# A two-layer decoder step on one core: the last branch chunk, the last output rows and one weight unit shared among engines, keys turned by VectorE and stored in small rows

## The chip, the cores and the metric

The kernel runs on one core of a Trainium2 chip. The core has a matrix engine (TensorE, PE), three other compute engines (VectorE or DVE, ScalarE or ACT, GpSimd or POOL) and SyncE (SP), which here issues nearly all DMAs. Every engine works through its own list of instructions in order; semaphores tie the lists together. The metric is the device time of one execution in microseconds (us), the median of several runs.

## What is computed

One step of a decoder with two layers, for 256 prompt tokens and 8 x 8 sample tokens (320 columns in all), model width 1024. Per layer, every block adds to x and begins with an RMS norm:

```
x = x + 0.5 * SwiGLU_1(rms(x))
h = rms(x); z = h @ w_in          # q, k, v of three dilated head groups and of a sink-GQA mixer, two gate logits
x = x + ( sigmoid(g_A) * (A @ w_branch_a) + sigmoid(g_B) * (B @ w_branch_b) ) @ w_out
x = x + 0.5 * SwiGLU_2(rms(x))
```

A and B are windowed attentions over the new tokens and, for the sample tokens, over cached keys and values. After the second layer a last RMS norm gives y. Outputs are y and the new key/value windows of every group, for prompt and sample: the old rows moved up, and the new keys and values, which must be stored token by token (row = token, columns = head features). Everything is float32.

## The kernel before

**Products in three passes.** Activations lie transposed: features on 128 partitions, 320 tokens in the columns. To keep float32 accuracy at the fast rate, weights and activations are each split into a rounded high part and a rest, and a 128x128 tile is three matmuls of 320 columns (`product`, L652 to L654): high x high, high weight x activation rest, weight rest x high. Weights come in units, mostly of 8 tiles (128x1024): SP loads a unit into `raw` (a ring of 4), ACT rounds it into `whi` (`round_unit`, L1044), DVE subtracts into `wlo` (`rest_unit`, L1268), PE uses both (rings of 4). SP loads unit n into `raw` once `wlo` of unit n - 4 is done; ACT rounds unit n once PE has finished unit n - 4.

**Stages of a layer.** Feed-forward part 1, the mixer, feed-forward part 2. The mixer runs 40 units of `w_in` (PE unit u, with scores, transposes and values of the attention between units, an order written out in `BEATS` and `TILES` and expanded by `mixer_steps`), 8 units of `w_branch` (6 tiles each), 8 units of `w_out`.

**Keys and values (step "R").** Unit u gives 128 columns of q, k, v or a gate. For each of the 7 key and 7 value chunks per layer, PE transposes the chunk in the middle of unit u + 3 (`token_rows`, L943 to L950; a key chunk takes three transposes, or two where `skips_first_rows` holds, which are the chunks of groups 0 and 3) into a PSUM bank; ACT copies it out (a key chunk into `kst`, a ring of 3, L1144 and L1145). SP stores it eleven loads behind its unit (`store_kv`, L565 and L571): for a key chunk one DMA for the prompt rows and one for the sample rows, each run 512 B long.

**Branches and w_out.** For each of 8 chunks m, PE multiplies both branches, DVE multiplies the two results by the gates (ma, mb: L1476, L1477), POOL adds them (L1604), ACT rounds the sum into mhi (L1227), POOL subtracts into mlo (L1607). In its loop ACT rounds weight unit 44 + m of the mixer just before mhi m. The first two w_out units run together: six of the eight chunks k for each, then k = 6 and k = 7 for both, each behind a wait for mlo k. Unit m writes bank 5 + m % 2 and waits until DVE has added unit m - 2 into x (`add_to_x`, L1292).

**Start.** The first four weight units come in halves; DVE forms the rests of halves (L1496), a sum of squares (tree, L1513), then the rest of unit 4 (L1268), then the reciprocal root (L1288) that the first feed-forward outputs need. POOL has nothing to do until 23 us.

**End.** After the last product DVE adds into x, ACT squares (L1073), PE sums with the other squares (L1031), ACT takes the root, DVE inverts and builds a diagonal (L1527), PE spreads it (L1035, two passes over 320 columns), DVE multiplies the 8 chunks of x in four instructions (L1535) and SP stores each part (L639).

## Time and profile before

| | |
|---|---|
| median of 3 runs | 1458.62 us (1458.22 to 1459.1) |
| profiled execution, its own time | 1459.63 us |
| its span, first to last instruction | 1457.8 us |
| mean granted TensorE clock | 0.997 of full speed |
| PE busy | 1445.3 us |
| DVE / ACT / POOL busy | 792.7 / 667.8 / 349.1 us |
| DMA moved | 349.78 MB, 240 GB/s |

The busy times overlap. The engine whose busy time nearly fills the span is the one whose instructions cost time; for the others it matters when they are done, and who waits for them.

### The profile page before, as it was taken

Reading aid. Unit: us, or ns where it says so; the run is one execution under the profiler, and the core shown is the slowest. Engines: PE = TensorE matmul, PEld = TensorE weight load, DVE = VectorE, ACT = ScalarE, POOL = GpSimd, SP = SyncE. Lnnn points to the kernel's source line nnn. Section 1 sums busy time; section 2 is a strip of 40 time slices with the busy share of each in tenths; the row PEclk is TensorE's granted clock in tenths of the full one; section 3 lists DMA queues with packets and bytes.
Section 4 is the critical chain, followed back from the end, with each engine's and each line's share of the span. In section 5 each row is a group of like instructions: output and inputs, shape, how many; then the busy total and the mean of one; then the engine's idle time right before and its main releaser. Section 6 shows DMA issues by size and latency. Waiting matters only on the chain.

```text
span 1457.8 us, 30750 instructions
## 1 busy us (share of the span) xinstructions
PE 1445.3 (99%) x11290; PEld 1410.5 (97%) x11290; DVE 792.7 (54%) x1266; ACT 667.8 (46%) x1107; POOL 349.1 (24%) x349
## 2 busy tenths in 40 slices
PE   9999999999999999999999999999999999999997
PEld 9999999999889999999999999999998899999997
DVE  6555445855445755554455554477555476555443
ACT  6444344454554544434444443445545445444442
POOL 1322112212115232221032221132121163222200
PEclk9999999999999999999999999999999999999998
DMA  9985566898764788546778846659877558884563
GB/s 321 348 290 181 166 202 202 315 346 292 264 216 148 262 322 305 169 143 199 235 300 305 285 146 181 202 200 342 292 265 294 171 191 288 314 283 144 162 195 110
DMA packets 94977, 349.78 MB, mean 240 GB/s; under 512 B 12336, under 2 KB 23984, under 8 KB 92208
## 3 DMA queue, kind: packets, MB, share of 16 engines
q1 hardware_dynamic: 94752, 348.64, 70.5%
q8 instruction: 54, 0.88, 0.2%
q14 instruction: 27, 0.22, 0.0%
q10 hardware_dynamic: 144, 0.03, 0.0%
HBM read 343.51 MB, written 94.37 MB: 300 GB/s over the span
## 4 chain that ended last, share of the span: by engine, by line
PE 94%; POOL 2%; DVE 1%; issue 1%; ACT 1%; DMA 1%; SPq 0%; DVEq 0%; ACTq 0%; POOLq 0%
PE ps L652 29%; PE ps L654 28%; PE ps L653 28%; PE ps L902 2%; PE ps L916 2%; POOL ma L1604 1%; PE ps L756 1%; PE ps L841 1%; POOL mlo L1607 0%; PE ps L804 0%; PE ps L766 0%; PE ps L831 0%; ACT whi L1044 0%; DMA x<-in_x 0%; PE ps L809 0%
## 5 line engine op out<-in xcount | busy, mean ns | idle before, releaser
L1268 DVE TENSOR_TENSOR wlo<-raw,whi 128x1024 fp32r<-128x1024 f32 (+2 forms) x412 | 482.9, 1172 | 385.2 <-ACT whi L1044 384.7
L652 PE MATMUL ps<-xhi,whi 128*128 128x320 f32 x2048 | 640.1, 313 | 0.8 <-DVE gate_s L1308 0.4
L654 PE MATMUL ps<-xhi,wlo 128*128 128x320 f32 x2048 | 632.8, 309 | 0.0
L653 PE MATMUL ps<-xlo,whi 128*128 128x320 f32 x2048 | 632.7, 309 | 0.0
L1044 ACT ACTIVATE whi<-raw 128x1024 fp32r<-128x1024 f32 (+2 forms) x412 | 395.7, 963 | 303.6 <-PE ps L654 300.7
L652 PEld LDWEIGHTS ps<-xhi,whi 128*128 128x128 f32 x2048 | 384.5, 188 | 9.9 <-issue 8.5
L653 PEld LDWEIGHTS ps<-xlo,whi 128*128 128x128 f32 x2048 | 384.7, 188 | 0.5
L654 PEld LDWEIGHTS ps<-xhi,wlo 128*128 128x128 f32 x2048 | 384.5, 188 | 0.0
L652 PE MATMUL ps<-act_hi,whi 128*128 128x320 f32 x704 | 217.5, 309 | 0.0
L653 PE MATMUL ps<-act_lo,whi 128*128 128x320 f32 x704 | 217.5, 309 | 0.0
L654 PE MATMUL ps<-act_hi,wlo 128*128 128x320 f32 x704 | 217.5, 309 | 0.0
L1560 POOL TENSOR_TENSOR up_s<-gate_s,up_s 128x320 f32<-128x320 f32 x88 | 86.1, 978 | 390.1 <-DVE up_s L1308 366.9
L652 PEld LDWEIGHTS ps<-act_hi,whi 128*128 128x128 f32 x704 | 132.2, 188 | 0.0
L653 PEld LDWEIGHTS ps<-act_lo,whi 128*128 128x128 f32 x704 | 132.2, 188 | 0.0
L654 PEld LDWEIGHTS ps<-act_hi,wlo 128*128 128x128 f32 x704 | 132.2, 188 | 0.0
L1553 POOL TENSOR_TENSOR ssq<-ssq,sq 128x320 f32<-128x320 f32 x47 | 47.6, 1012 | 302.3 <-ACT sq L1066 242.0
L1086 ACT ACTIVATE gate_s<-gate_s 128x320 f32<-128x320 f32 x88 | 41.4, 471 | 160.0 <-DVE gate_s L1308 160.0
L1564 POOL TENSOR_TENSOR act_lo<-up_s,act_hi 128x320 f32 x88 | 87.4, 994 | 69.1 <-ACT act_hi L1095 69.1
L1132 ACT ACTIVATE zs<-ps 128x320 f32<-128x320 f32 x80 | 35.0, 438 | 130.8 <-PE ps L654 130.8
L1599 POOL TENSOR_TENSOR t<-zs,rinv 128x320 f32<-128x320 f32 x46 | 43.2, 939 | 210.8 <-ACT zs L1132 210.8
L1308 DVE TENSOR_TENSOR gate_s<-ps,rinv 128x320 f32<-128x320 f32 x88 | 43.2, 491 | 81.6 <-PE ps L654 81.5
L1095 ACT ACTIVATE act_hi<-up_s 128x320 f32 (+1 forms) x88 | 41.6, 473 | 67.6 <-POOL up_s L1560 67.6
(155 smaller groups left out, 1178.0 us busy)
## 6 DMA issues: line engine op xcount, KB each, us to landing
out_new_a_sample<-in_cache_a SPq DMA_DIRECT2D x128, 510.0 KB, 5.3
raw<-in_ffn_gate SPq DMA_DIRECT2D x87, 512.0 KB, 3.7
raw<-in_ffn_up SPq DMA_DIRECT2D x87, 512.0 KB, 4.7
raw<-in_w_in SPq DMA_DIRECT2D x80, 512.0 KB, 4.8
kvc<-in_kcache SPq DMA_DIRECT2D x52, 512.0 KB, 6.5
kvc<-in_vcache SPq DMA_DIRECT2D x52, 512.0 KB, 5.7
raw<-in_ffn_down SPq DMA_DIRECT2D x64, 384.0 KB, 3.2
raw<-in_ffn_down SPq DMA_DIRECT2D x64, 320.0 KB, 3.0
```

The lines of the kernel that those rows point to most:

```text
L652: pe.matmul(out, w0, hi, start=first, stop=False)
L653: pe.matmul(out, w0, lo, start=False, stop=False)
L654: return pe.matmul(out, w1, hi, start=False, stop=last)
L1044: nc.scalar.activation(whi[:, (base + s) % RING, 0:tiles * P], raw[:, (base + s) % RAW, 0:tiles * P], ACT.Copy).then_inc(whi_done, 1)
L1086: nc.scalar.activation(gate_s[:, s // 2, :], gate_s[:, s // 2, :], ACT.Silu)\
L1095: nc.scalar.activation(dst, up_s[:, s // 2, :], ACT.Copy).then_inc(acthi_done, 1)
L1268: nc.vector.tensor_tensor(wlo[:, (base + s) % RING, 0:tiles * P], raw[:, (base + s) % RAW, 0:tiles * P], whi[:, (base + s) % RING, 0:tiles ...
L1308: nc.vector.tensor_tensor((gate_s, up_s)[s % 2][:, s // 2, :], ps[:, s, 0:TOK], rinv[:, :], ALU.mult).then_inc(taken, 1)
L1553: nc.gpsimd.tensor_tensor(ssq[:, :], ssq[:, :], sq[:, slot, :], ALU.add).then_inc(ssq_done, 1)
L1560: nc.gpsimd.tensor_tensor(up_s[:, q, :], gate_s[:, q, :], up_s[:, q, :], ALU.mult)\
L1564: nc.gpsimd.tensor_tensor(chunk(act_lo, j), up_s[:, q, :], chunk(act_hi, j).bitcast(F32), ALU.subtract).then_inc(actlo_done, 1)
L1599: nc.gpsimd.tensor_tensor(t1[:, n % T1, :], zs[:, n % 2, :], by[:, :], ALU.mult).then_inc(t1_done, 1)
```

## The change

- **Keys on DVE.** A key chunk is no longer transposed by PE and copied by ACT. Two units behind its own, DVE turns it within blocks of 32x32 (`transpose`, step "D") into `kst`, now a ring of 7. Because only blocks are turned, 32 features of a token lie together, so SP stores runs of 128 B, in twelve DMAs per chunk (4 for the prompt, 8 for the sample), and it does so at loads 42, 44, ... 54 of the mixer (the `w_branch` and `w_out` loads). SP's wait for all key stores at the end of the mixer stays where it was.
- **Last branch chunk.** For m = 7 DVE adds and subtracts in place of POOL.
- **Third bank.** w_out uses banks 5, 6, 2 in turn and waits for the add of unit m - 3.
- **Weight unit 4.** Its rest is formed by POOL's first instruction; DVE waits for it after the first feed-forward output, and then reports it.
- **End.** PE runs 3 and 6 idle products (128x128, `ones` by `ones`) around the last sum of squares; DVE copies the spread values to SBUF and multiplies 6 chunks of x, POOL the last two, each stored by its own DMA.

```diff
-YPARTS = ((0, 3), (3, 5), (5, 7), (7, 8))
+YPARTS = ((0, 3), (3, 5), (5, 6))
+YPOOL = (6, 7)
+WARM_END = (3, 6)
-KST = 3
+KST = 7
+KEYS_LATER = 2
+BLK = 32
+KEY_STORES = (42, 44, 46, 48, 50, 52, 54)
-BK_WO = 5
+BK_WO = (5, 6, 2)
...
         steps.append(("U", u))
+        if u - KEYS_LATER in K_UNITS:
+            steps.append(("D", u - KEYS_LATER))
...
                 if kind == "k":
                     nk = K_UNITS.index(KV_UNITS[n])
+                    sp.wait_ge(kturn_done, L * 7 + nk + 1)
+                    src, done = kst[:, nk % KST, :].rearrange("p (t f) -> p t f", f=BLK), kst_out[nk % KST]
+                    t0 = P // BLK if skips_first_rows(KV_UNITS[n]) else 0
+                    dst = prompt.rearrange("l n (t p) v h d -> l p (n t) v (h d)", p=BLK)
+                    for q in range(P // BLK):
+                        rows, f0 = slice(BLK * q, BLK * (q + 1)), heads + BLK * q
+                        to = dst[at(L), :, :, kv, f0:f0 + BLK].rearrange("l p t f -> (l p) t f")
+                        sp.dma_start(to, src[rows, t0:SEQ // BLK, :]).then_inc(done, 16)
+                        for half in range(2):
+                            to = sample[at(L), 4 * half:4 * half + 4, :, kv, f0:f0 + BLK].rearrange(
+                                "l b t f -> (l b) t f")
+                            sp.dma_start(to, src[rows, SEQ // BLK + half, :]).then_inc(done, 16)
+                    return
...
                     for n, u in enumerate(KV_UNITS):
-                        if u + ROWS_LATER + 8 == v:
+                        if COLS[u][0] == "v" and u + ROWS_LATER + 8 == v:
+                            store_kv(L, n)
+                        elif COLS[u][0] == "k" and KEY_STORES[K_UNITS.index(u)] == v:
                             store_kv(L, n)
...
                 def token_rows(u):
-                    if COLS[u][0] == "k":
-                        src = qk[:, qk_slot(*COLS[u]), :]
-                        pe.wait_ge(rope_done, L * 17 + QK_UNITS.index(u) + 1)
...
                     if m >= 2:
-                        pe.wait_ge(taken, L * NR + R_WO + m + RING - 1)
+                        if m >= 3:
+                            pe.wait_ge(taken, L * NR + R_WO + m + RING - 2)
                         w_out(m, range(KD)).then_inc(unit_used, 1)
...
+            for _ in range(WARM_END[0]):
+                pe.matmul(ps[:, 0, 0:P], ones[:, :], ones[:, :], start=True, stop=True)
             pe.wait_ge(sq_done, (last + 1) * KD)
...
+            for _ in range(WARM_END[1]):
+                pe.matmul(ps[:, 0, 0:P], ones[:, :], ones[:, :], start=True, stop=True)
             pe.wait_ge(diag_done, 1)
...
                     early = first and L == 0 and f == 0
-                    if early:
-                        rest_unit(L, U_GU[f] + 4, i, 4, 0, tiles[0])
                     if first:
                         invert(L * 3 + 2 * f)
...
-                        if not (early and s == 0):
+                        if early and s == 0:
+                            dve.wait_ge(lo4_done, 1)
+                            dve.sem_inc(wlo_done, 1)
+                        else:
                             rest_unit(L, U_GU[f] + 4, i, 4, s, tiles[s])
...
+                    elif kind == "D":
+                        nk = K_UNITS.index(n)
+                        dve.wait_ge(rope_done, L * 17 + QK_UNITS.index(n) + 1)
+                        t0 = P if skips_first_rows(n) else 0
+                        nc.vector.transpose(kst[:, nk % KST, t0:TOK], qk[:, qk_slot(*COLS[n]), t0:TOK])\
+                            .then_inc(kturn_done, 1)
...
+                    if m == KD - 1:
+                        dve.wait_ge(taken, L * NR + R_BR + m + RING + 1)
+                        nc.vector.tensor_tensor(ma[:, m % 2, :], ma[:, m % 2, :], mb[:, m % 2, :], ALU.add)\
+                            .then_inc(last_mab, 1)
+                        dve.wait_ge(mhi_done, (L + 1) * KD)
+                        nc.vector.tensor_tensor(mlo[:, m, :], ma[:, m % 2, :], mhi[:, m, :].bitcast(F32), ALU.subtract)\
+                            .then_inc(last_mlo, 1)
                     rest_unit(L, U_BR + 4, 0, 0, m, BR_TILES if m < 4 else UT)
...
             dve.wait_ge(xhi_done, (3 * DEPTH + 1) * KD)
+            nc.vector.tensor_copy(rms[:, :], ps[:, BK_S, 0:TOK]).then_inc(spread_sb, 1)
...
+            pool.wait_ge(whi_done, RAW + 1)
+            nc.gpsimd.tensor_tensor(wlo[:, 0, :], raw[:, 0, :], whi[:, 0, :].bitcast(F32), ALU.subtract)\
+                .then_inc(lo4_done, 1)
             for L in range(DEPTH):
                 ffn_pool(L, 0)
                 mixer_pool(L)
                 ffn_pool(L, 1)
+            pool.wait_ge(spread_sb, 1)
+            pool.wait_ge(xhi_done, (3 * DEPTH + 1) * KD)
+            for m in YPOOL:
+                nc.gpsimd.tensor_tensor(x[:, m, :], xg[:, m, :], rms[:, :], ALU.mult).then_inc(y_pool, 1)
```

## Rows read from the trace of the kernel before

**Rows 1.** The page, busy time, share of the span, instructions of each engine.

```profile
PE 1445.3 (99%) x11290; PEld 1410.5 (97%) x11290; DVE 792.7 (54%) x1266; ACT 667.8 (46%) x1107; POOL 349.1 (24%) x349
```

**Rows 2.** Timeline of PE (start, us, engine, line) in a unit with three key transposes.

```profile
279.35 0.31 PE L654 MATMUL ps<-xhi,wlo 128*128 128x320 f32 x1
279.50 0.27 PE L943 MATMUL ps<-const,qk 128*128 128x128 f32 x1
279.61 0.27 PE L944 MATMUL ps<-const,qk 128*128 128x128 f32 x1
...
279.98 0.30 PE L653 MATMUL ps<-xlo,whi 128*128 128x320 f32 x1
```

**Rows 3.** Groups of DVE (busy, mean ns | idle before), and busy time by stretch.

```profile
L1358 DVE STREAM_SHUFFLE sq<-zs 128x320 f32<-128x320 f32 x34 | 17.8, 523 | 0.2
...
277.00:284.00 7.00, 7.00 (x94) 6.68 (x96) 6.86 (x13) 4.13 (x7) 3.17 (x2) 1.00 0.62 191
```

**Rows 4.** Timeline of ACT, DVE and PE at the start.

```profile
16.76 1.04 ACT L1044 ACTIVATE whi<-raw 128x1024 fp32r<-128x1024 f32 x1
...
17.98 1.28 DVE L1496 TENSOR_TENSOR wlo<-raw,whi 128x512 fp32r<-128x512 f32 x2
...
20.31 2.14 DVE L1288 RECIPROCAL rinv<-rms 128x320 f32<-128x320 f32 x1
...
23.04 0.41 PE L652 MATMUL ps<-xhi,whi 128*128 128x320 f32 x1 [0.39 <-DVE gate_s L1308]
```

**Rows 5.** Timeline of DVE and POOL, alone and against each other.

```profile
4.84 1.01 DVE L1283 SCALAR_TENSOR_TENSOR xlo<-x,gains,xhi 128x320 fp32r<-128x320 f32 x2 [3.44 <-ACT xhi L1245]
...
459.52 0.88 POOL L1604 TENSOR_TENSOR ma<-ma,mb 128x320 f32<-128x320 f32 x1
...
474.48 1.11 POOL L1553 TENSOR_TENSOR ssq<-ssq,sq 128x320 f32<-128x320 f32 x1 [2.53 <-ACT sq L1066]
...
474.77 1.17 DVE L1283 SCALAR_TENSOR_TENSOR xlo<-x,gains,xhi 128x320 fp32r<-128x320 f32 x1
```

**Rows 6.** Timeline of ACT and PE in w_out, and a wait of PE (total, times, longest).

```profile
466.86 1.05 ACT L1044 ACTIVATE whi<-raw 128x1024 fp32r<-128x1024 f32 x1
...
471.71 0.42 PE L652 MATMUL ps<-mhi,whi 128*128 128x320 f32 x1 [0.25 <-POOL mlo L1607]
...
PE ps L652 <- DVE x L1292: 0.5, 2, 0.2
```

**Rows 7.** SP's queue: timeline, issue ns (min/median/max), DMA groups (KB each, landing), queue.

```profile
305.36 1.34 SPq L571 DMA_DIRECT2D out_new_a_sample<-vnew  x2
...
441.87 0.33 SPq L500 DMA_DIRECT2D raw<-in_w_branch  x1
...
475.03 0.35 SPq L500 DMA_DIRECT2D raw<-in_ffn_gate  x1
...
L565 SPq DMA_DIRECT2D out_new_a_prompt<-kst x12: 432/459/944, 285.8 to 1052.0; - x12
...
raw<-in_w_out SPq DMA_DIRECT2D x16, 512.0 KB, 3.6
...
gains<-in_gains ACTq DMA_DIRECT2D x1, 28.0 KB, 2.9
...
q10 hardware_dynamic: 144, 0.03, 0.0%
```

**Rows 8.** The end: a stretch's busy time and clock, chain, timeline, issue ns.

```profile
245.94 0.54 PE ps L659 x2
...
1449.00:1450.00 1.00, 0.00 (x0) 0.00 (x0) 0.66 (x2) 0.19 (x1) 0.00 (x0) 0.59 0.00 0
...
1450.04 1.45 PE ps L1035 x2
...
1451.56 3.01 DVE L1535 TENSOR_TENSOR x<-wide,ps 128x960 f32<-128x960 f32 x4 [1.58 <-PE ps L1035]
...
L639 SPq DMA_DIRECT2D out_y<-x x4: 332/350/558, 1452.7 to 1454.6; - x4
```

More of the change, by code:

```diff
@@ L72 @@
 K_UNITS = [u for u in KV_UNITS if COLS[u][0] == "k"]
+V_UNITS = [u for u in KV_UNITS if COLS[u][0] == "v"]
 QK_UNITS = [u for u, c in enumerate(COLS) if c[0] in "qk"]
@@ L298, in build @@
             vnb = sb("vnb", [HALF, 2, P], F32, att)
-            kst = sb("kst", [P, KST, 3 * P], F32, att)
+            kst = sb("kst", [P, KST, TOK], F32, att)
             e = sb("e", [P, 2 * NBK * P], F32, att)
@@ L393, in build @@
         mab_done = sem("mab_done")
+        last_mab = sem("last_mab")
+        last_mlo = sem("last_mlo")
+        lo4_done = sem("lo4_done")
+        y_pool = sem("y_pool")
+        spread_sb = sem("spread_sb")
         mhi_done = sem("mhi_done")
@@ L545, in store_kv @@
                 heads = P * c
[L546 removed]
+                prompt, sample = a[f"new_{name}_prompt"], a[f"new_{name}_sample"]
+                w = sample.shape[2]
+                sample = sample[:, :, w - NT:w, :, :, :].rearrange("l b t v h d -> l b t v (h d)")
                 if kind == "k":
                     nk = K_UNITS.index(KV_UNITS[n])
[L549 to L553 removed]
+                    sp.wait_ge(kturn_done, L * 7 + nk + 1)
[11 more added lines that the diff above has]
+                    return
@@ L554, in store_kv @@
+                sp.wait_ge(kvtok_done, L * 7 + V_UNITS.index(KV_UNITS[n]) + 1)
+                cols = slice(v_slot(g, c) * P, (v_slot(g, c) + 1) * P)
+                src = vtok[:, :, cols]
+                if g < NG:
                     if g == 0:
                         src = vtok[P // 2:P, :, cols]
-                    parts = [(slice(4 * half, 4 * half + 4), new_rows(g, c)[:, half, :]) for half in range(2)]
-                t0 = 0 if g in (1, 2) else 1
-                dst = a[f"new_{name}_prompt"]
@@ L559, in store_kv @@
-                if kind == "v" and g < NG:
-                    t0 = 0
-                    dst = dst.rearrange("l n (p t) v h d -> l p (n t) v (h d)", t=2)
-                else:
-                    dst = dst.rearrange("l n (t p) v h d -> l p (n t) v (h d)", p=P)
-                dst = dst[at(L), :, :, kv, heads:heads + P].rearrange("l p t f -> (l p) t f")
-                sp.dma_start(dst, src[:, t0:2, :]).then_inc(done, 16)
-                dst = a[f"new_{name}_sample"]
-                w = dst.shape[2]
@@ L568, in store_kv @@
-                dst = dst[:, :, w - NT:w, :, :, :].rearrange("l b t v h d -> l b t v (h d)")
-                for batches, new in parts:
-                    to = dst[at(L), batches, :, kv, heads:heads + P].rearrange("l b t f -> (l b) t f")
-                    sp.dma_start(to, new).then_inc(done, 16)
+                    dst = prompt.rearrange("l n (p t) v h d -> l p (n t) v (h d)", t=2)
+                else:
+                    src = vtok[:, 1:2, cols]
+                    dst = prompt.rearrange("l n (t p) v h d -> l p (n t) v (h d)", p=P)
@@ L573, in mixer_loads @@
+                sp.dma_start(dst[at(L), :, :, kv, heads:heads + P].rearrange("l p t f -> (l p) t f"), src)\
+                    .then_inc(v_out, 16)
+                for half in range(2):
+                    to = sample[at(L), 4 * half:4 * half + 4, :, kv, heads:heads + P].rearrange("l b t f -> (l b) t f")
+                    sp.dma_start(to, new_rows(g, c)[:, half, :]).then_inc(v_out, 16)
             def mixer_loads(L):
@@ L992, in w_out @@
                     for k in ks:
-                        mm = product(ps[:, BK_WO + m % 2, 0:TOK], m % RING, k, mhi[:, k, :], mlo[:, k, :],
+                        mm = product(ps[:, BK_WO[m % 3], 0:TOK], m % RING, k, mhi[:, k, :], mlo[:, k, :],
                                      k == 0, k == KD - 1)
@@ L1600, in mixer_pool @@
                 norm = L * 3 + 2
-                for m in range(KD):
+                for m in range(KD - 1):
                     pool.wait_ge(taken, L * NR + R_BR + m + RING + 1)
```

87 lines of the change are left out of this document (37 added, 50 removed).

## The prediction

> All times are in microseconds (us). Sums are made against the profiled execution: its span is 1457.8, its own time 1459.63, some 1.0 above the median of 1458.62. I carry differences over to the median. A measurement of this kernel tells about 0.2% (2.9) from no change.
>
> **What bounds the kernel.** I began with the busy shares. TensorE (PE) is busy for 1445.3 of 1457.8 and VectorE (DVE) for 54% [rows 1]. So almost only two things can pay: instructions taken off PE, and the few places where PE stands still. Then I read PE's own timeline for those places: one after the first four units [rows 4], two around the start of w_out in each layer [rows 6], and the end, where the last product is over at 1447 and what follows is a chain on other engines [rows 8]. What is moved lands on DVE, on GpSimd (POOL) and on SyncE's DMA queue (SP), so I read these next [rows 3, 5, 7].
>
> **Key transposes off PE.** In a unit with three of them the stream goes from 279.35 to 279.98. Two ordinary steps of 0.15 would have taken 0.29, so they cost 0.34; the transposes follow each other at 0.11, so a unit with two costs 0.23 [rows 2]. A layer has 4 units of the first kind and 3 of the second (those that skip rows): 2.05, and 4.1 for both layers. ScalarE (ACT) also loses two copies per unit; it waits for PE anyway, which is worth nothing.
>
> **The turn on DVE.** No transpose of DVE is in the trace. The nearest single-input operation on 128x320 is the shuffle, 0.52; a subtraction of 1024 columns, about 1.2 as half of the merged pair doubled, is an upper bound [rows 3, 4]. The first three turns fall where DVE is busy 6.86 of 7.00 [rows 3], so they push later work back by 1.6 to 3.6. The cover is the ring of four rounded weight units. ACT rounds a unit once PE has finished the one four before it, DVE subtracts, and both are done some 2.3 into the three units of 3.5 that still lie ahead of its use: 8 of slack. I take 0 for PE. Without that cover it would be 1.6 to 3.6 per layer.
>
> **Third PSUM bank, last chunk.** In w_out PE waits twice per layer. First for the last mlo: 0.25 of waiting shown, and with the dispatch around it about 0.4. Then for add_to_x to empty a bank, again 0.25 each and about 0.5 with dispatch and a slow first product (0.42 for 0.31) [rows 6]. A third bank removes the second: -0.5 per layer. DVE's addition and subtraction (0.5 each) instead of POOL's would remove the first, if ACT is free to round the chunk between them. ACT rounds unit 51 (the fourth of w_out) just ahead of it, at 466.86 [rows 6], and that depends on the queue.
>
> **The stores on SP.** A key chunk was two DMAs among the w_in loads; it becomes twelve, at loads 42, 44, ... 54. A new sample store has the form of today's vnew stores: two take 1.34, so 0.67 with the gap. A prompt store has 256 runs, as today's kst store, 0.43 to 0.94, mostly 0.46 [rows 7]. So a group takes 4 x 0.50 + 8 x 0.67 = 7.4, between 7.2 and 8.2. Two branch units of PE take only 5.3 (36 products at 0.147), so SP falls behind. Walked forward from the load of unit 46 at 441.87: five loads at 0.37 and three groups come before the load of unit 51, so it is issued at 441.9 + 1.8 + 22.2 = 465.9, where today nothing holds it back, and lands 3.6 later, at 469.5 [rows 7]. Then ACT needs 1.05 for it and 0.5 for the chunk, and DVE 0.5: last_mlo at 471.7 to 471.9. PE gets there at 471.3. So a wait of 0.4 to 0.6 remains, as today. With groups of 7.2 it is gone; with 8.0 it is 2.3. Behind it, the load for the first unit of the second feed-forward part (475.03 today) leaves at about 485, since SP first waits for all key stores to land and every later load stands behind that wait. The ring has slack for this one, but four loads and four cache copies then leave in a bunch, and the sum of squares ahead of that part may wait 0 to 1. Together, per layer: -0.5 for the bank, 0 for the last chunk (-0.4 to +1.9), +0.4 for the later loads. I take -0.1 per layer, -0.2 in all (-1.8 to +4).
>
> The rows themselves, 128 B instead of 512 B, are hard to price: no packet of 128 B is in the trace. The gains load has 28 KB in 224-B rows and shares a queue of 144 packets that rounds to 0.0% of 16 engines' span [rows 7], under 0.08 per packet. With 1280 packets a key chunk then costs less than 6.4 of the 16 engines' time; in proportion to bytes (160 KB of a load of 512 KB that lands in 3.6) about 1. Both are under the 7.4 that SP takes to issue them, so the issue sets the pace. I take nothing more. The Trainium skill, "DMA: Bandwidth & Descriptors", Specifications, speaks against this: below 512 B a transfer is done as read-modify-write, off line rate. If that doubled each packet's cost, it would still lie inside that upper bound, and the sum would stand.
>
> **Start.** The subtraction of unit 4 leaves DVE, where it stood ahead of the reciprocal. The reciprocal starts at 20.31 and PE is idle 0.39 before 23.04 [rows 4]. If it could run elsewhere at no cost, 0.5 would be gained. But POOL and DVE shut each other out. A POOL operation of 320 columns takes 0.88 by itself, DVE's xlo 0.5. Where POOL asks at 474.48 while DVE runs, it takes 1.11, and the xlo that DVE issues next, at 474.77, takes 1.17 [rows 5]: it stood behind POOL, which had asked first. At the start ACT ends the rounding at 17.80, POOL asks at about 17.88, and DVE's two half subtractions for unit 3, which PE is about to need, are due at 17.98 [rows 4]. POOL needs 1024/320 x 0.88 = 2.8. So: POOL until 20.7, first half (0.64) until 21.4, second until 22.0, reciprocal (2.14) until 24.1, first output 24.6. PE would start unit 3 at 21.4 in place of about 19.1 and unit 4 at 24.9 in place of 23.04: +1.9. If DVE gets its first half in before POOL, the same walk gives +1.6. I take +1.8. By the Trainium skill, "GPSIMD Engine Reference", 3.1, POOL needs 4497 ns for 2048 columns; half of that, 2.25 as an estimate, would make the loss about 1.3.
>
> **End.** PE's clock is 0.59 of full between 1449 and 1450, 2 us after the products ended, so L1035 takes 1.45, where the same work took 0.54 (320 columns in two passes) at full clock [rows 8]. The idle products are meant to bridge this: 128 columns are 0.22 each, six are 1.3, which ends 0.15 after diag is ready. If the clock stays, -0.75 + 0.15 = -0.6. Against that, SP now issues five stores. DVE copies the spread values first (0.4, as its last chunk), then multiplies 960, 640 and 320 columns, by columns of the 3.01 for 2560: 1.1, 0.75, 0.4. The last three stores leave back to back at 0.40 each [rows 8], the last one some 3.6 behind L1035, where it was 3.1: +0.5. Together -0.1; I take 0 (-0.6 to +0.7, the upper end if the clock falls anyway).
>
> **Sum.** -4.1 - 0.2 + 1.8 + 0 = -2.5: 1456.1, which is -0.17%.
>
> **Rivals.**
> *The start pays.* POOL's request comes more than 1.2 late (a late load of unit 4) or the reciprocal and halves don't wait for it. Then -0.5 instead of +1.8: 1453.8. Rows 5 speak against it; that the order hangs on 0.1 speaks for it only a little, since both orders lose.
> *SP falls behind further*, and the kernel is slower than before. Each 0.1 on a group is 0.3 on the wait for last_mlo, in two layers 0.6. From 7.4 the kernel has 2.5 to lose; it breaks even at groups of 7.8, and is slower by 0.2% at 8.3, if three DMAs in four take 0.75 as some do in the busy part (kst stores up to 0.94). With 8.5 it would be 1462.7. For it: 84 small DMAs in 50 us on one queue. Against: the medians.
> *The stall at the start also costs the clock.* PE idles 2.3; at the end of the kernel 2.2 of near idleness brought half clock. Three us at half clock cost 1.5: 1457.6.
> *The stores do no harm at all* (groups under 7.2): -0.9 per layer instead of -0.1, 1454.5.
>
> **Chances.** Forecast 0.42; start pays 0.22; harmless stores 0.13; clock 0.09; SP behind 0.14. The likeliest case's own range is 1454.6 to 1458.2. All cases: 1452.6 to 1460.2, which leaves out both gains together and the worst of SP. Faster by over 0.2% means under 1455.7: both gaining cases, nearly all, and a fifth of the forecast: 0.41. Slower by over 0.2% means above 1461.5: most of "SP behind" and the outer end of the clock case: 0.12. Within: 0.47.
>
> **What would show it.** The three L943 to L946 steps gone from the key units and each gap 0.23 or 0.34 shorter. In the first 25 us: a POOL wlo of about 2.8, DVE's L1496 starting near 20.7, PE idle before unit 3. At SP: groups of twelve stores between the loads of w_branch and w_out, and their length; the load of unit 51 against 465.9. On PE: the wait for DVE's last mlo, none for x. At the end: L1035 at 0.6 or 1.4, and the last store's distance from it. I am wrong if PE doesn't wait before unit 3, or if the stores are issued much faster or slower than 0.6 each.

## The result, and the profile after

Six runs of each on one chip: 1463.8 us median for the changed kernel (1463.15 to 1467.52) against 1458.86 (1458.22 to 1460.34). The ratio is 1.0036 with an interval of 1.0025 to 1.0046: the change made the kernel 0.36% slower. The prediction was 1456.1, with a range to 1460.2.

The page of after. The first line answers to [rows 1], the next two are parts of the DMA count and its queues, and the last is the head of the chain that ended last.

```profile
PE 1444.8 (99%) x11272; PEld 1409.4 (96%) x11272; DVE 799.7 (55%) x1283; ACT 661.8 (45%) x1079; POOL 347.2 (24%) x348
...
DMA packets 107267, 349.80 MB, mean 239 GB/s; under 512 B 28208, under 2 KB 36400, under 8 KB 104496
...
q1 hardware_dynamic: 107040, 348.65, 70.5%
...
PE 90%; SPq 3%; DMA 2%; DVE 2%; ACT 1%; issue 1%; POOL 0%; DVEq 0%; POOLq 0%; ACTq 0%
```

The span rose from 1457.8 to 1461.7 while PE's busy time fell from 1445.3 to 1444.8: PE has less work and stands still for longer. SP's queue has 3% of the chain, and DMA 2%. Where PE stands still is in its table of waits (total, times, longest):

```profile
PE ps L680 <- DVE xlo L1302: 3.2, 2, 1.9
PE ps L680 <- DVE mlo L1510: 2.0, 2, 1.1
PE ps L680 <- DVE wlo L1529: 1.7, 1, 1.7
...
PE ps L687 <- POOL ssq L1587: 0.7, 2, 0.4
```

The third is at the start, the second in w_out, the first and the last at the start of the second feed-forward part, once per layer. To see which stage loses what, I took the start of the first product of each stage from PE's timelines; the differences are the lengths of the stages. The columns behind after are experiments that follow:

| stage | before | after | no key stores | one group earlier | spread | spread, start undone |
|---|---|---|---|---|---|---|
| to the first down product | 163.94 | 166.35 | 164.97 | 165.29 | 165.81 | 164.09 |
| layer 1, w_in and attention | 202.25 | 200.86 | 200.84 | 200.92 | 201.17 | 200.58 |
| layer 1, w_branch and w_out | 50.67 | 51.15 | 49.65 | 51.36 | 49.66 | 49.66 |
| layer 1, gate and up of part 2 | 155.42 | 157.66 | 155.43 | 155.42 | 155.43 | 155.42 |
| layer 2, w_in and attention | 203.27 | 200.32 | 200.31 | 200.31 | 200.33 | 200.31 |
| layer 2, w_branch and w_out | 50.67 | 51.12 | 49.66 | 50.70 | 49.66 | 49.66 |
| layer 2, gate and up of part 2 | 155.42 | 158.17 | 155.42 | 155.43 | 155.41 | 155.43 |
| gate and down products to the end | 88.47 | 88.31 | 88.30 | 88.30 | 88.30 | 88.30 |

Stages that no kernel changes (the feed-forward parts between) are left out; they agree within 0.02. After against before: +2.41 at the start, -1.39 and -2.95 in w_in and attention, +0.48 and +0.45 in w_out, +2.24 and +2.75 at the second feed-forward part, -0.16 at the end; the sum is 3.8, the difference of the spans.

**SP's queue.** The issue times of the two kinds of key store (ns, min/median/max), then SP's timeline around the load of unit 51, the first of the two that begin at 467.81, and the last loads before the second feed-forward part:

```profile
L574 SPq DMA_DIRECT2D out_new_a_prompt<-kst x48: 417/448/1444, 422.4 to 1193.9; - x48
...
L578 SPq DMA_DIRECT2D out_new_a_sample<-kst x96: 602/612/647, 423.2 to 1195.0; - x96
...
443.29 1.44 SPq L574 DMA_DIRECT2D out_new_a_prompt<-kst  x1
...
466.51 1.26 SPq L578 DMA_DIRECT2D out_new_a_sample<-kst  x2
467.81 0.92 SPq L516 DMA_DIRECT2D raw<-in_w_out  x2
468.77 0.43 SPq L574 DMA_DIRECT2D out_new_a_prompt<-kst  x1
...
475.95 0.92 SPq L516 DMA_DIRECT2D raw<-in_w_out  x2
476.92 0.43 SPq L574 DMA_DIRECT2D out_new_b_prompt<-kst  x1
...
484.10 0.45 SPq L516 DMA_DIRECT2D raw<-in_w_out  x1
485.88 0.38 SPq L516 DMA_DIRECT2D raw<-in_ffn_gate  x1
```

From 443.29 to 484.55 SP never pauses: groups of 7.2 with two loads (0.92) between them, 8.1 to 8.2 from one pair of loads to the next (467.81 to 475.95). PE takes 5.3 for two branch units, and for two units of w_out 48 products at 0.147, 7.1: SP falls behind in both. The loads of 53 and 54 leave at 475.95, that of 55 at 484.10, and the first of the feed-forward part at 485.88, which was 475.03 in before [rows 7]. A load of this part is now 11 late.

The lateness is one of the issue, not of the transfer. The load of unit 51 lands 3.7 after its issue and that of unit 55 4.0, where before has 3.5 and 4.2. And the DMA engines have less to do than before in this stretch, not more (before, then after; the last two numbers are their busy share and GB/s):

```profile
440.00:490.00 50.00, 49.36 (x335) 48.62 (x332) 35.25 (x48) 24.63 (x40) 25.90 (x24) 1.00 0.61 202
440.00:490.00 50.00, 48.72 (x348) 47.97 (x345) 29.24 (x43) 21.14 (x35) 21.90 (x20) 1.00 0.47 143
```

**What this does to ACT and DVE.** First ACT's rounding of units 51 and 55 and the chunk of x behind the latter, then DVE's timeline behind the late load of unit 55, then one row of PE (start, us, and in brackets the idle time ahead of an instruction):

```profile
471.61 1.06 ACT L1072 ACTIVATE whi<-raw 128x1024 fp32r<-128x1024 f32 x1 [2.66 <-DMA raw<-in_w_out]
...
488.18 1.06 ACT L1072 ACTIVATE whi<-raw 128x1024 fp32r<-128x1024 f32 x1 [3.72 <-DMA raw<-in_w_out]
489.14 0.55 ACT L1091 ACTIVATE xhi<-x,gains 128x320 fp32r<-128x320 f32 x1
...
485.77 0.48 DVE L1311 SCALAR_TENSOR_TENSOR x<-ps,x 128x320 f32<-128x320 f32 x1
489.34 1.23 DVE L1287 TENSOR_TENSOR wlo<-raw,whi 128x1024 fp32r<-128x1024 f32 x1 [3.09 <-ACT whi L1072]
490.48 1.18 DVE L1302 SCALAR_TENSOR_TENSOR xlo<-x,gains,xhi 128x320 fp32r<-128x320 f32 x1
491.58 0.48 DVE L1311 SCALAR_TENSOR_TENSOR x<-ps,x 128x320 f32<-128x320 f32 x1
492.10 1.23 DVE L1287 TENSOR_TENSOR wlo<-raw,whi 128x1024 fp32r<-128x1024 f32 x1
...
498.74 1.15 DVE L1302 SCALAR_TENSOR_TENSOR xlo<-x,gains,xhi 128x320 fp32r<-128x320 f32 x1
...
473.61 0.42 PE L680 MATMUL ps<-mhi,whi 128*128 128x320 f32 x1 [1.13 <-DVE mlo L1510]
```

In DVE's list each chunk of w_out is an addition to x, the rest of a weight unit, and the rest of that chunk of x. The weight unit in the middle comes from a load issued far ahead. ACT's list has the same order: it rounds the weight unit and then the chunk of x (xhi). So when the load is late, the x work behind it is late on both engines, although it has no part in that unit: x was complete at 486.25, ACT rounded it at 489.14 and DVE formed its rest at 490.48. DVE waits 3.09 for unit 55 until 489.34 and then can only work off the list at 2.75 per chunk (489.34, 492.10, 494.85, 497.60), so the next part's x rests trail PE until the sum of squares is done. In before the same list ran behind PE with pauses of 0.5 to 0.7. Ahead of that, the load of unit 51 lands at 471.53, ACT rounds the unit at 471.61 and only then the last chunk, and last_mlo is late: PE waits 1.13 at 473.61; the 0.25 of [rows 6] was the same wait.

**The start.** DVE and POOL after, then PE's wait for unit 3; answers to [rows 4]:

```profile
18.94 2.39 POOL L1649 TENSOR_TENSOR wlo<-raw,whi 128x1024 fp32r<-128x1024 f32 x1 [18.48 <-ACT whi L1072]
...
19.03 3.44 DVE L1529 TENSOR_TENSOR wlo<-raw,whi 128x512 fp32r<-128x512 f32 x2
22.40 2.14 DVE L1307 RECIPROCAL rinv<-rms 128x320 f32<-128x320 f32 x1
...
21.93 0.42 PE L680 MATMUL ps<-xhi,whi 128*128 128x320 f32 x1 [1.73 <-DVE wlo L1529]
```

POOL is 0.09 ahead of DVE, and DVE's two halves take 3.44 where they took 1.28: nearly all of POOL's 2.39 lies in them. By the Trainium skill, "SBUF — State Buffer", Who interferes with whom, a DVE instruction with two SBUF inputs contends with a GpSimd instruction that reads SBUF; this trace agrees.

### The profile page after: what moved, and what is told of

It is laid out like the page before. It is cut to its first block, busy times and chain, and to the rows that moved or that the text cites. A ratio compares the mean times of both kernels' runs of the same rounds, so it can differ in the third digit from the quotient of the medians.

```text
span 1461.7 us, 30811 instructions
## 1 busy us (share of the span) xinstructions
PE 1444.8 (99%) x11272; PEld 1409.4 (96%) x11272; DVE 799.7 (55%) x1283; ACT 661.8 (45%) x1079; POOL 347.2 (24%) x348
## 2 busy tenths in 40 slices
DMA packets 107267, 349.80 MB, mean 239 GB/s; under 512 B 28208, under 2 KB 36400, under 8 KB 104496
## 3 DMA queue, kind: packets, MB, share of 16 engines
q1 hardware_dynamic: 107040, 348.65, 70.5%
## 4 chain that ended last, share of the span: by engine, by line
PE 90%; SPq 3%; DMA 2%; DVE 2%; ACT 1%; issue 1%; POOL 0%; DVEq 0%; POOLq 0%; ACTq 0%
PE ps L680 28%; PE ps L682 27%; PE ps L681 27%; SPq L578 2%; PE ps L930 2%; PE ps L944 2%; DMA raw<-in_w_out 1%; DVE wlo L1287 1%; SPq L574 1%; PE ps L784 1%; ACT whi L1072 1%; PE ps L869 1%; PE ps L832 0%; PE ps L794 0%; PE ps L859 0%
```

## The experiments

Each was timed beside runs of before on the same chip, in four sets; the medians of before were 1458.94, 1458.81, 1459.08 and 1459.25. The ratios are against these. Differences to after are differences of medians against the 1463.8 above, which was not measured in the same sets, so tenths in them mean little.

### The start undone

```diff
+                    if early:
+                        rest_unit(L, U_GU[f] + 4, i, 4, 0, tiles[0])
...
-            pool.wait_ge(whi_done, RAW + 1)
-            nc.gpsimd.tensor_tensor(wlo[:, 0, :], raw[:, 0, :], whi[:, 0, :].bitcast(F32), ALU.subtract)\
-                .then_inc(lo4_done, 1)
```

> The kernel after, with the subtraction of unit 4 at the start given back to DVE, ahead of the reciprocal; all else as in after. Theory A (the shared port: POOL's 1024 columns hold up DVE's halves of unit 3 and all behind them): PE's first down product (activation out) comes some 1.3 earlier than in after, DVE's halves take 1.28 again in place of 3.44, and the kernel is 1.3 faster than after, 1.0027 of the kernel before. Rival B (the start was late only because the first loads landed 1.07 later in that run): no change against after, 1.0036. The waits around w_out and the second feed-forward part stay.

Measured: 1461.45 (1459.4 to 1464.05), 1.0020 (1.0011 to 1.0029): 2.35 faster than after, where 1.3 was expected. DVE's halves take 1.28 again and PE has no wait before units 3 and 4. From the first product to the first down product it is 155.58 in its profile and 157.50 in that of after, 1.9 longer. Not all of this is POOL against DVE, because the stretch also depends on when the weights and x land. ACT's squares of x (`wide<-x`) start 5.6 behind PE's first product both in before and in after; there the stretch is 156.15 and 157.50, a loss of 1.35. In this run they start 4.9 behind it. What the rest of the 2.35 is stays open; the clock, further down, is one candidate.

### POOL behind DVE's halves

```diff
+            pool.wait_ge(wlo_done, 2 * RAW)
             pool.wait_ge(whi_done, RAW + 1)
             nc.gpsimd.tensor_tensor(wlo[:, 0, :], raw[:, 0, :], whi[:, 0, :].bitcast(F32), ALU.subtract)\
```

> The kernel after, where POOL takes unit 4 only once both halves of unit 3 are done by DVE (a wait more ahead of POOL's subtraction). Theory A (the loss is the order on the port, not the move): the halves take 1.28 again, POOL works beside DVE's reciprocal, which reads one input, and PE's third and fourth unit come as early as in before or up to 0.5 earlier: 1.3 to 1.8 faster than after, 1.0024 to 1.0027 of before. Rival B (the reciprocal is held up by POOL too, so POOL is simply too slow for this place): the reciprocal waits some 2.4 and PE loses 1 to 2 ahead of unit 4, 1.0036 or more.

Measured: 1461.71 (1460.53 to 1463.19), 1.0017 (1.0008 to 1.0026), 2.1 faster than after: as good as undoing the move. Its timeline of DVE and POOL:

```profile
18.63 1.29 DVE L1529 TENSOR_TENSOR wlo<-raw,whi 128x512 fp32r<-128x512 f32 x2
20.39 2.15 DVE L1307 RECIPROCAL rinv<-rms 128x320 f32<-128x320 f32 x1 [0.47 <-ACT rms L1077]
...
20.00 2.41 POOL L1650 TENSOR_TENSOR wlo<-raw,whi 128x1024 fp32r<-128x1024 f32 x1 [19.54 <-DVE wlo L1529]
```

POOL's 2.41 and the reciprocal's 2.15 lie over each other and neither is longer than alone: the reciprocal has one SBUF input. The order of the two engines was the loss, not the work on POOL. Whether something is gained over DVE doing all depends on the arrivals. Here ACT's squares start 5.6 behind the first product, as in before, and the reciprocal begins 11.94 behind it (20.39) against 12.52 in before (20.31 [rows 4], with the first product at 7.79); the stretch is 155.57 against 156.15. In the run above, with unit 4 on DVE and the squares 4.9 behind, both are as good: 11.95 and 155.58. Now the reciprocal waits 0.47 for ACT's rms, so no more than this 0.6 can be had, and the medians don't show it.

### Stores earlier, in the same groups of twelve

```diff
-KEY_STORES = (42, 44, 46, 48, 50, 52, 54)
+KEY_STORES = (28, 30, 32, 34, 36, 38, 40)
```

> The kernel after with the seven key stores issued behind loads 28, 30, ... 40 of the mixer in place of 42, 44, ... 54, where the loads of the units are issued well ahead of use; nothing else changes. Theory A (SP's queue: 84 DMAs in 50 us delay the loads of w_out's and of the next part's first units): load of unit 51 no later than in before, no wait for a weight rest or an x rest at the second feed-forward part, no wait for last_mlo; the kernel is 4 to 6 faster than after, 0.9995 to 1.0008 of before. Rival B (it is the added DMAs themselves, or DVE's turns, that slow others wherever they stand): gain under 1.5, 1.0026 or more. Rival C (the stall moves with the stores: PE waits for a unit's rest in the projections or the attention instead): the waits in w_out go, but new waits of some 1 to 3 per layer show at loads 30 to 42.

Measured: 1465.7 (1464.59 to 1467.88), 1.0049 (1.0035 to 1.0062): 1.9 slower than after. Rival C. w_out and the second feed-forward part are clean (49.66 and 155.42 in both layers), and w_in with attention takes 206.91 and 205.03. The waits, and one stretch of SP's timeline:

```profile
PE ps L944 <- DMA kvc<-in_vcache: 6.0, 6, 2.5
...
377.59 0.44 SPq L574 DMA_DIRECT2D out_new_a_prompt<-kst  x1
378.08 1.26 SPq L578 DMA_DIRECT2D out_new_a_sample<-kst  x2
379.38 0.45 SPq L516 DMA_DIRECT2D raw<-in_w_in  x1
379.87 3.18 SPq L619 DMA_DIRECT2D kvc<-in_vcache  x4
```

The cache blocks for the attention stand behind the groups (one from 372.21 to 379.34) and come too late for PE: 6.0 in six waits. The rest of what the two stages lose, 10.8 in all against after, comes at least in part from the clock. The profile grants 1.2 GHz in place of 2.4 GHz from 384.9 to 391.7 and from 1108.5 to 1111.9, around waits of PE for cache blocks; 10.2 at half clock cost up to 5.1, by my estimate.

### No key stores

```diff
-                    for q in range(P // BLK):
-                        rows, f0 = slice(BLK * q, BLK * (q + 1)), heads + BLK * q
...
-                        sp.dma_start(to, src[rows, t0:SEQ // BLK, :]).then_inc(done, 16)
...
-                            sp.dma_start(to, src[rows, SEQ // BLK + half, :]).then_inc(done, 16)
```

> The kernel after without any store of new keys (so that part of the output is left out); transposes, DVE's turns and all else stay as in after. This is the most that the stores can cost. Theory A (all of the loss but the start's comes from the stores): 5 to 6.5 faster than after, 0.999 to 1.0002 of before: transposes -4.1, third bank up to -1.0, last chunk up to -0.8, start +1.3, and whatever the run of after lost at its first loads. Rival B (DVE's turns or the idle products cost as well): less than 3.5 faster than after, 1.0012 or more.

Measured: 1455.69 (1454.1 to 1456.97), 0.9977 (0.9968 to 0.9986), 8.1 faster than after, more than the 5 to 6.5 that I expected. The stage table shows where: nothing but w_out (49.65) and the second feed-forward part (155.43) differs from after by more than the start's scatter. Of the 8.1 that the stores cost, these two stages hold 7.9.

### Which property of the stores: their number, their rows, their place

The first kernel leaves out the eight sample stores of each chunk, the second the four prompt stores.

> The kernel after without the eight DMAs per key chunk that store the sample keys (that part of the output is left out): 56 of the 84 DMAs of a layer are gone, but only a fifth of the 128-B rows, since the prompt stores have 256 rows each and a sample store 32. Theory A (SP's issue time): a group takes 4 x 0.45 = 1.8 in place of 7.2, SP never falls behind, and the kernel is 6 to 8 faster than after, 0.9982 to 0.9995 of before (leaving out all key stores gave 1455.7). Rival B (the many small rows load the DMA engines, so that the weights land late): under 2 faster, 1.002 or more. Rival C (both): in between.

Measured: 1455.89, 0.9977 (0.9967 to 0.9986).

> The kernel after without the four DMAs per key chunk that store the prompt keys (that part of the output is left out): only 28 of the 84 DMAs are gone, but four fifths of the 128-B rows. Theory A (SP's issue time): a group takes 8 x 0.62 = 5.0 every two loads, where PE takes 5.3 to 6 for two units: SP just keeps pace but is late by up to one group, so 4 to 7 faster than after, 0.999 to 1.001 of before. Rival B (small rows): as without any key store, 8 faster than after, 0.998. It tells less than the run without sample stores.

Measured: 1455.65, 0.9974 (0.9963 to 0.9984).

Both are as fast as the kernel with no key stores. Without the sample stores three quarters of a layer's small rows are still stored at the late places (four fifths in a chunk with 256), and the loss is gone: this speaks against rival B. With eight DMAs of 0.61 per chunk it is gone as well; 8.2 faster than after is what I had written for rival B and not the 4 to 7 of theory A, so this run by itself doesn't tell them apart. Its timeline explains it by the issue time: such a group with its gaps and two loads is 6.2 (455.70 to 461.90), over the 5.3 of two branch units but under the 7.1 of two w_out units, so SP catches up where the groups of after, at 8.2, fall further behind. The loss isn't in proportion to the DMAs or to the rows. Between 6.2 and 8.2 it goes from nothing to all of it; that the edge lies at what PE takes for two units is my reading, not measured.

The profile of the run without prompt stores shows one thing more, at the start, where it is built as after. PE waits 1.89 for unit 3, until 21.04, and from 22.44 to 25.86 the granted clock is 1.2 GHz and not 2.4 GHz (the number ahead of the last two is the clock; all of after's products there ran at 1.00):

```profile
22.50:25.80 3.30, 3.30 (x14) 3.30 (x14) 2.18 (x4) 1.46 (x3) 0.88 (x1) 0.50 0.93 321
```

The stretch to the first down product is 159.18 in it, 1.7 more than in after. So the prediction's third rival, that the stall at the start also costs the clock, does happen in at least one execution, at about its price; of the eight profiles with this start, one has it.

The third kernel keeps the twelve DMAs and the bytes, but writes 512-B rows:

```diff
+                    per = (SEQ // BLK - t0) // (P // BLK)
...
-                        sp.dma_start(to, src[rows, t0:SEQ // BLK, :]).then_inc(done, 16)
...
+                        to = dst[at(L), :, q * per:(q + 1) * per, kv, f0:f0 + P].rearrange("l p t f -> (l p) t f")
+                        sp.dma_start(to, kst[rows, nk % KST, t0 * BLK:t0 * BLK + per * P].rearrange(
+                            "p (t f) -> p t f", f=P)).then_inc(done, 16)
...
+                            to = sample[at(L), 4 * half + q:4 * half + q + 1, :, kv, f0:f0 + P].rearrange(
...
-                            sp.dma_start(to, src[rows, SEQ // BLK + half, :]).then_inc(done, 16)
+                            sp.dma_start(to, kst[BLK * q:BLK * q + NT, nk % KST, TOK - P:TOK]).then_inc(done, 16)
```

> The kernel after with the same twelve DMAs and the same bytes per key chunk at the same places, but each writes rows of 512 B (128 features of a token) in place of 128 B, so that the keys of the output stand at wrong places; the prompt rows are a quarter as many. Theory A (SP's issue time per DMA): groups still take 7 or more, the load of unit 51 still leaves at 467 to 468, and the time is that of after within 1.5, 1.0026 to 1.0040 of before. Rival B (small rows): 5 to 8 faster than after, 0.998 to 1.0002.

Measured: 1455.32 (1454.41 to 1457.67), 0.9976 (0.9966 to 0.9987): the number of rival B. But it doesn't tell the theories apart, because my edit changed the issue times too:

```profile
L575 SPq DMA_DIRECT2D out_new_a_prompt<-kst x48: 319/333/1443, 421.2 to 1181.0; - x48
...
L580 SPq DMA_DIRECT2D out_new_a_sample<-kst x96: 276/312/1181, 421.7 to 1181.7; - x96
```

A group is now 4 x 0.33 + 8 x 0.31 and the gaps, 4.4, and SP keeps pace. I had taken the issue time as fixed per DMA; it depends on the DMA's shape, so the expectation of theory A failed on a premise and not on the queue. What decides is a kernel with all DMAs and all rows as in after, put elsewhere:

```diff
-KEY_STORES = (42, 44, 46, 48, 50, 52, 54)
+KEY_STORES = (24, 1)
...
-                    for q in range(P // BLK):
+                    for q in (quarter,):
...
-                        elif COLS[u][0] == "k" and KEY_STORES[K_UNITS.index(u)] == v:
-                            store_kv(L, n)
+                        elif COLS[u][0] == "k":
+                            quarter = v - KEY_STORES[0] - K_UNITS.index(u) * (P // BLK)
+                            if quarter in range(P // BLK):
+                                store_kv(L, n, quarter)
```

> The kernel after with the 84 key stores of a layer spread: three of them (one quarter of a chunk) behind each of the loads 24 to 51, in place of twelve behind every second of 42 to 54. Theory A (SP's issue time; between 350 and 465 SP issues for only 1 to 3 of every 10 in before, so 1.8 for each load of 3 to 6 fits): no wait for the cache blocks, for last_mlo beyond 0.5, or for a weight or x rest at the second feed-forward part; 5.5 to 8 faster than after, 0.998 to 1.0000 of before, near the run without key stores. Rival B (each small store also delays the transfers that run at its time, wherever it stands): gain under 3, 1.0015 or more.

Measured: 1455.3 (1454.71 to 1458.03), 0.9979 (0.9970 to 0.9988): all 8.5 come back, with the same 84 DMAs and the same 128-B rows. SP's timeline in it:

```profile
446.86 0.33 SPq L516 DMA_DIRECT2D raw<-in_w_branch  x1
447.24 0.43 SPq L574 DMA_DIRECT2D out_new_a_prompt<-kst  x1
447.71 1.27 SPq L578 DMA_DIRECT2D out_new_a_sample<-kst  x2
449.13 0.34 SPq L516 DMA_DIRECT2D raw<-in_w_out  x1
```

1.8 behind each load, and SP is free again before the next one is due. Rival B, that each small store delays the transfers wherever it stands, is refuted at these places.

This kernel keeps the start of after, and its eleven runs fall into two groups: seven from 1454.71 to 1455.44 and four from 1457.30 to 1458.03. The kernels below with the start repaired have no such upper group. A drop of the clock at the start in some executions would make such a gap, but no trace of one of the four is kept.

### Are there two costs behind the backlog?

```diff
-KEY_STORES = (42, 44, 46, 48, 50, 52, 54)
+KEY_STORES = (40, 42, 44, 46, 48, 50, 52)
```

> The kernel after with the seven groups of twelve stores behind loads 40, 42, ... 52 in place of 42, ... 54: one group more lies in the time where SP still has slack, and none behind load 54. Theory A (SP's backlog has two separate costs: the load of unit 51, still behind four groups in a row, and the last loads before the second feed-forward part with the x rests behind them): unit 51 leaves at 467 to 468 as in after and PE's wait of 1.1 for last_mlo stays in both layers (1.5 per layer with the bank's 0.5 against the runs without stores), but the load of unit 55 leaves near 477 in place of 484.1 and that of ffn_gate near 479, so the waits for wlo and xlo at the second feed-forward part go: 5.0 faster than after (2.24 + 2.75 by the two traces), 1458.8, 0.9990 to 1.0010 of before. Rival B (the wait at that part is for the landing of the key stores or comes from the copies that leave in a bunch, not from the late last loads): that part gets under 1.5 faster, 1462 or more. Rival C (any backlog costs the same): all goes or nothing.

Measured: 1458.88 (1457.19 to 1460.92), 0.9996 (0.9987 to 1.0005), 4.9 faster than after. Its wait in w_out, its first ready weight rest after the backlog, and SP's last loads:

```profile
PE ps L680 <- DVE mlo L1510: 2.2, 2, 1.4
...
479.95 1.23 DVE L1287 TENSOR_TENSOR wlo<-raw,whi 128x1024 fp32r<-128x1024 f32 x1 [2.42 <-ACT whi L1072]
...
466.98 0.93 SPq L516 DMA_DIRECT2D raw<-in_w_out  x2
...
475.16 1.39 SPq L516 DMA_DIRECT2D raw<-in_w_out  x3
477.88 0.35 SPq L516 DMA_DIRECT2D raw<-in_ffn_gate  x1
```

The two costs part as expected. Unit 51 is as late as in after and the wait for last_mlo stays. Unit 55 leaves at about 476 in place of 484.10, DVE gets its list moving at 479.95 in place of 489.34, and the second feed-forward part takes 155.42 and 155.43. That part's loss was the late last loads. SP's wait for the stores to land (477.88 against the three loads that end at 476.55: 1.3, as in after) stands here too and costs nothing.

### Both repairs together

> The kernel after with both repairs: the key stores spread by three behind loads 24 to 51, and the subtraction of unit 4 at the start back on DVE. Theory A (two separate losses, which add): the spread gave 1455.3 and the start alone 2.3, so 1453.0, 0.9960 of before (0.9950 to 0.9970). Rival B (in both runs part of the gain was the same): 1454.5 or more, 0.9972 or more.

Measured: 1453.49 (1453.02 to 1453.83), 0.9963 (0.9950 to 0.9976), 0.5 from what was expected. The two losses add, and this is the fastest of the study: 5.6 under before, 10.3 under after.

> As before this one, but the start is repaired by the order on the port: unit 4 stays on POOL and starts behind DVE's two halves of unit 3, beside the reciprocal. Theory A (DVE's reciprocal reads one input and isn't held up by POOL; ACT's rms sets when it starts, so nothing is gained over DVE doing all): the same as with unit 4 on DVE within 0.7. Rival B (POOL delivers unit 4 later than DVE would and PE waits for it): 1 slower than that.

Measured: 1453.54 (1453.19 to 1454.11 in five executions; a sixth took 2861.43, which nothing here explains), 0.9962 (0.9950 to 0.9975), the same as with unit 4 on DVE. Its profile has a gap of 1.5 in layer 1 where the others have 0 to 0.7 ("issue", before a product with a cache block).

### The turn three times

```diff
+                        for spare in range(2):
+                            dve.wait_ge(spare_done[spare], L * 7 + nk)
+                            nc.vector.transpose(kst[:, KST + spare, t0:TOK], qk[:, qk_slot(*COLS[n]), t0:TOK])\
+                                .then_inc(spare_done[spare], 1)
```

> The kernel with both repairs, where DVE makes each of the seven key turns of a layer three times (twice more into two spare slots), 0.37 to 0.50 each: 6.2 of DVE work more per layer, most of it in the 30 us where DVE is busy 6.86 of 7. Theory A (the four rounded units of the ring cover DVE, so the turn costs PE nothing): within 0.7 of the kernel with both repairs. Rival B (DVE is at its limit there and each microsecond is passed on to PE): up to 6 per layer, 3 to 12 slower; and then one turn alone would cost 1.5 to 3 per layer, which would stand against the step that took 0.

Measured: 1454.11 (1453.63 to 1454.5), 0.9968: 0.6 above the kernel without the extra turns, for 12.4 more of work on DVE in the two layers. Layer 2's w_in and attention takes 200.31 in both; layer 1 has a gap of 0.7 of the "issue" kind. Rival B, 3 to 12 slower, is out: by the medians the fourteen extra turns of a layer cost at most 0.3, and the seven of the change half of that.

### The third bank alone, on the kernel before

```diff
-BK_WO = 5
+BK_WO = (5, 6, 2)
...
-                        pe.wait_ge(taken, L * NR + R_WO + m + RING - 1)
+                        if m >= 3:
+                            pe.wait_ge(taken, L * NR + R_WO + m + RING - 2)
```

> The kernel before with the third PSUM bank for w_out alone. Theory A (PE's second wait in w_out, for add_to_x, 0.25 and about 0.5 with its slow first product, is gone, and with it alone): 0.5 per layer, 1.0 in all, 0.9993 of before. Rival B (nothing, since the wait for last mlo merely grows): 1.0000. The bank and the last chunk together took 1.0 per layer off in the runs without key stores.

Measured: 1458.04 (1457.12 to 1458.69), 0.9992 (0.9983 to 1.0001). The times alone can't tell this from nothing; the stage can: 50.18 in both layers where before has 50.67. The wait for x is gone and that for mlo stays (0.5 in total, 2 times).

## Why the prediction was wrong

The step that failed is "+0.4 for the later loads", and beside it "0 for the last chunk": together I took -0.1 per layer, and the two stages show +2.7 and +3.2. The working was made against the spans, and there the whole miss is 6.3: -2.5 forecast, +3.8 found. Of it 4.2 is the later loads (2.24 + 2.75 less 0.8), 1.9 the last chunk (+0.98 and +0.95 beside the bank's -0.5), 0.6 the start as profiled, -0.2 the transposes and -0.2 the end. Between the medians the miss is 7.7; the profiled run of before stood 1.0 above the median to which the forecast was carried, and that of after 0.3 below its own.

- **Transposes off PE, -4.1:** right. With SP out of the way (last column against before) 1.67 and 2.96 less, the second with a gap of 0.8 that before has at 1033 and none of the changed kernels has: 3.8 without it. The gain is in after too.
- **The turn on DVE, 0:** right, and for the reason given. Three times as much costs at most 0.6 in all. One takes 0.50 for 320 columns and 0.37 for 192, by its row in the trace of after (ns, min/median/max):

```profile
L1396 DVE STREAM_TRANSPOSE kst<-qk x14: 369/498/506, 283.2 to 1062.6; 128x320 f32<-128x320 f32 x8, 128x192 f32<-128x192 f32 x6
```

- **Third bank, -0.5 per layer:** right, -0.49 by itself.
- **Last chunk, 0 per layer:** wrong by 1.0 per layer. Moved to DVE it would be worth 0.5 when the load of unit 51 is in time (49.66 against the 50.18 of the bank alone). The walk forward gave its issue at 465.9, and it was 467.81. Of the 1.9, 1.0 is PE itself, which in that run was later by as much; 0.4 is the three groups (8.2 for the one that began with a prompt store of 1.44, and 7.2 twice, for 22.2 walked); 0.5 is the loads between and the gaps, at 0.45 to 0.48 rather than 0.37. I priced DMAs by medians where SP had no pause to make good one slow issue.
- **Later loads, +0.4 per layer:** this was the failure. I followed the late load to its weight unit and found slack in the ring. I didn't follow it to what stands behind that unit in the lists of ACT and DVE, the rounding and the rests of x, which have no ring; nor did I see that after a stall DVE needs 2.75 per chunk and so catches up by only 0.8 for each 3.5 of PE. "The sum of squares ahead of that part may wait 0 to 1" saw the place and not the price; the load itself left at 485.88, where the walk had about 485.
- **Small rows, nothing:** right at these places; the 128-B rows don't show in the time once the issue is spread. The queue's share of the DMA engines is 70.5% in before (12336 packets under 512 B), 70.5% in after and 72.0% with the stores spread (28208 in both); the kernel with the bank alone, with before's DMAs, has 71.4%, so the shares don't resolve what the rows cost. The rule of the Trainium skill weighed there ("DMA: Bandwidth & Descriptors", Specifications, on transfers below 512 B) is neither confirmed nor refuted: what it costs lies beside other work.
- **Start, +1.8:** right in mechanism, and about right in size: 1.35 at equal arrivals, 2.35, 2.1 and 1.8 between medians (start undone, POOL behind the halves, spread with and without the repair). POOL took 2.39 and not 2.8. "POOL and DVE shut each other out" was too wide: the reciprocal isn't held up. The remark that a free place for unit 4 would gain 0.5 fits the profile of the run with POOL behind DVE (0.6 less than before at equal arrivals), but no median shows it.
- **End, 0:** right, -0.16. The clock stayed at its full level of 2.4 GHz, and the end is as long as expected, as far as its rows show, because the copy and five stores took back most of what it gave:

```profile
1454.00:1455.00 1.00, 0.88 (x6) 0.37 (x4) 0.08 (x1) 0.00 (x0) 0.00 (x0) 1.00 0.03 8
...
1454.18 0.70 PE L1063 MATMUL ps<-diag,ones 80*128 80x320 f32 x2
...
1454.92 0.49 DVE L1566 COPY rms<-ps 128x320 f32<-128x320 f32 x1 [0.93 <-PE ps L1063]
1455.33 2.27 DVE L1569 TENSOR_TENSOR x<-wide,ps 128x960 f32<-128x960 f32 x3
```

The product took 0.70 at clock 1.00 behind twelve idle passes (six idle products of two passes each), where [rows 8] have 1.45 with the stretch ahead at 0.59.

The rival that came true is "SP falls behind further". Its mechanism and sign were right, but it was tied to groups of 8.3 and more, with a break-even at 7.8; it happened with groups of 7.2 to 8.2. The price per 0.1 of a group counted one wait of two. The rival on the clock came true in one of the later profiles and was no part of this miss: in the profile of after the clock stays at its full level until the products are done.

## What to carry to other kernels

When DMAs are added to an in-order queue, compare the time one burst takes to issue with the time between the loads that it stands among, and follow the first late load through everything that the engines that work on it do after it in their lists, not only to its own consumer. The same 84 stores per layer cost 8 us in groups of twelve and nothing in threes. If an operation is moved from VectorE to GpSimd to run at the same time, look at what VectorE does beside it: two subtractions with two SBUF inputs lost 2.2 us here, a reciprocal with one lost nothing. Before moving it, look at which other engine the next step waits for, and compare starts against the first product, not against the start of the span.

## What was unexpected of the hardware

- SP's time to issue a DMA depends on its shape and isn't in proportion to its bytes or its rows: 0.61 for 32 rows of 128 B from 32 partitions, about 0.63 for 32 rows of 512 B (vnew), 0.31 for 8 rows of 512 B from 8 partitions, and 0.45 for a prompt store with 128 or 256 rows of 128 B, 0.33 with rows of 512 B. Why 256 rows take less than 32 stays open. Single issues take up to 1.44 in after, and with no pause in the queue they are not made good.
- A POOL subtraction of 128x1024 takes 2.39 to 2.42, below the 2.8 worked out in proportion from 320 columns at 0.88; the two sizes together give 2.14 ns for a column and some 0.2 that every operation pays.
- PE shows gaps of 0.2 to 1.5 that no event explains ("issue"), one each in twelve of the fifteen profiles: at a product with a cache block in layer 1 (313 to 316) in ten of them, and of 0.8 in layer 2 (1033) in before and in the kernel with the bank alone. One profiled stage can be wrong by that much.
- After a stall of PE the granted clock fell to 1.2 GHz for 3.4 in some profiles and stayed at 2.4 GHz in others. The wait of 1.89 at the start brought it in the run without prompt stores, the one of 1.73 in after didn't; the wait of 2.03 at the second feed-forward part of layer 2 brought it with POOL behind the halves (1218.5 to 1221.9), the one of 1.86 in after didn't. What decides it stays open.
